# Dot products that read h from SBUF instead of a PSUM copy, and a second PSUM accumulator for the expert sums

### Which function is being tuned?

```python
def peer(h, w_q, keys, u_tab, v_tab):       # xb: a block of 128 tokens of h
    q = (xb @ w_q).reshape(BLOCK, PEER_HEADS, D_QUERY)
    s1 = jnp.einsum('thd,hnd->thn', q[..., :half], keys[0])
    s2 = jnp.einsum('thd,hnd->thn', q[..., half:], keys[1])
...
    sv, pos = lax.top_k(cand, PEER_TOPK)
    eidx = jnp.take_along_axis(cidx, pos, axis=-1)
    g = jax.nn.softmax(sv, axis=-1)
    act = jax.nn.gelu(jnp.einsum('thkd,td->thk', u_tab[eidx], xb), approximate=False)
    wgt = (g * act.astype(jnp.float32)).astype(xb.dtype)
    return jnp.einsum('thk,thkd->td', wgt, v_tab[eidx])
...
        xp = xp + gp2 * peer(hp, *pprm)
        xs = xs + gs2 * peer(hs, *pprm)
```

### What does the change do?

The PSUM copy of h and its semaphore are removed, and the dots read h from its SBUF tile. Where an SBUF h tile is written anew, the writer waits for the dots that read it. The accumulator alternates between slots 0 and 1 of `ps`; TensorE's first matmul of job j waits for the sum of job j-2 to be added. `add_up` moves from tick 2 to tick 10 and stands behind `weigh` in the order of sides.

```diff
--- before.py
+++ after.py
@@ -1416,9 +1416,7 @@
         ss, ms, rt, rstd = (sb(n, [P, 3 * NT]) for n in ("ss", "ms", "rt", "rstd"))
         ps = mem.enter_context(nc.psum_tensor("t_ps", [P, 4, D], F32))
         banks = ps[:].rearrange("p a (b c) -> p (a b) c", b=2)
-        acc, hp = ps[:, 0, :], ps[:, 1, :]
         S = {n: K.sem("t_" + n) for n in (
-            "hp_set",
             "squares", "mean", "root", "rstd", "scaled", "h_done", "turned", "hT_done", "iota_in", "keys_in",
             "q_done", "q_copied", "s_done", "s_copied", "wq_used", "grow_in", "own", "chosen", "over_done", "exp_ready",
             "eid_turned", "eidT_set", "u_used", "gelu_ready", "wgt_ready", "wgt_turned", "cleared", "wz_set", "wz_late", "v_used", "gated", "summed",
@@ -1675,10 +1673,8 @@
 
                 def dot(j, r):
                     n = j * PICKS + r
-                    if r == 0:
-                        dve.wait_ge(S["hp_set"], j + 1)
                     dve.wait_ge(u_in[n % R], 16 * (n // R + 1))
-                    V.scalar_tensor_tensor(uring[:, n % R, :], uring[:, n % R, :], 1.0, hp, ALU.mult, ALU.mult,
+                    V.scalar_tensor_tensor(uring[:, n % R, :], uring[:, n % R, :], 1.0, h_of(j), ALU.mult, ALU.mult,
                                            accum_out=dots[:, j % 2, r:r + 1]).then_inc(S["u_used"], 1)
 
                 def turn_indices(j):
@@ -1694,7 +1690,7 @@
 
                 def add_up(j):
 
-                    yield 2
+                    yield 10
                     i = tile(j)
                     dve.wait_ge(S["v_used"], down_count(j, PICKS))
                     if j == LAST:
@@ -1707,7 +1703,7 @@
                         dve.wait_ge(S["summed"], j)
                     if done_by(POST_SLOT, j + 1):
                         dve.wait_ge(S["mixed"], done_by(POST_SLOT, j + 1))
-                    V.tensor_tensor(y, acc, grow[:], ALU.mult).then_inc(S["gated"], 1)
+                    V.tensor_tensor(y, ps[:, j % 2, :], grow[:], ALU.mult).then_inc(S["gated"], 1)
                     dve.wait_ge(S["gated"], j + 1)
                     V.tensor_tensor(x[:, i, :], x[:, i, :], y, ALU.add).then_inc(S["summed"], 1)
 
@@ -1796,7 +1792,7 @@
                     yield 48
                     invert(n)
                     dve.wait_ge(S["pair_in"], 32 * (PAIRS["keys", i] + 1))
-                    dve.wait_ge(S["hp_set"], i + 3)
+                    dve.wait_ge(S["u_used"], (i + 3) * PICKS)
                     m = own(V.scalar_tensor_tensor(h_of(j), x[:, i, :], rstd[:, n:n + 1], pair[:, 0, :], ALU.mult, ALU.mult))
                     yield 50
                     after_own(m)
@@ -1811,9 +1807,9 @@
                     pass
                 for s in range(JOBS + 1):
                     beside = choices(s) if s < JOBS else iter(())
-                    sides = [Side(add_up(s - 2))] if s >= 2 else []
-                    if s:
-                        sides.append(Side(weigh(s - 1)))
+                    sides = [Side(weigh(s - 1))] if s else []
+                    if s >= 2:
+                        sides.append(Side(add_up(s - 2)))
                     if s == 2:
                         sides.append(Side(pad_glu()))
                     for i in at_slot(POST_SLOT, s):
@@ -1845,19 +1841,10 @@
                     act.wait_ge(S["mean"], n + 1)
                     nc.scalar.activation(rt[:, n:n + 1], ms[:, n:n + 1], ACT.Sqrt).then_inc(S["root"], 1)
 
-                def to_psum(j):
-                    if j < NT:
-                        act.wait_ge(S["h_done"], j + 1)
-                    else:
-                        act.wait_ge(S["h2_done"], j - NT + 1)
-                    nc.scalar.copy(hp, h_of(j)).then_inc(S["hp_set"], 1)
-
                 def spread(j):
 
                     yield 0
                     act.wait_ge(S["u_used"], (j + 1) * PICKS)
-                    if j + 1 < JOBS:
-                        to_psum(j + 1)
                     nc.scalar.activation(gelu[:], dots[:, j % 2, :], ACT.Gelu).then_inc(S["gelu_ready"], 1)
                     yield 3
                     act.wait_ge(S["wgt_turned"], j + 1)
@@ -1934,7 +1921,6 @@
                         nc.scalar.activation(cv[:, k, :], cv[:, k, :], ACT.Silu, bias=b, scale=g).then_inc(S["silu_done"], 1)
                     yield 45
                     act.wait_ge(S["mixed"], i + 1)
-                    act.wait_ge(S["hp_set"], i + 3)
                     square(h_of(j), i, n)
                     yield 47
                     root(n)
@@ -1974,8 +1960,6 @@
                         act.wait_ge(S["s_done"], b)
                         nc.scalar.copy(s01[:, 0, (b - 1) // 2, (b - 1) % 2, :], banks[:, 4 + (b - 1) % 2, 0:P]).then_inc(S["s_copied"], 1)
                 turned(2, 2 * NT)
-                act.wait_ge(S["hT_done"], 2 * NT)
-                to_psum(0)
                 for b in range(NC + 1):
                     if b == 13:
                         Side(exponents(0)).run(0)
@@ -2182,8 +2166,8 @@
                         run_sides(sides, 4 * c)
                         if c == 0:
                             pe.wait_ge(S["wz_set"], 2 * j + 1)
-                            if j:
-                                pe.wait_ge(S["gated"], j)
+                            if j >= 2:
+                                pe.wait_ge(S["summed"], j - 1)
                         if c == 16:
                             pe.wait_ge(S["wz_set"], 2 * j + 2)
                         for a in range(2):
@@ -2194,7 +2178,7 @@
                                 if a == 0:
                                     pe.wait_ge(landed[n % R], 16 * (n // R + 1))
                                 first = (16 * g + c % 16) * 32 + (16 if c < 16 else 0)
-                                last = nc.tensor.matmul(acc[32 * g:32 * g + 32, a * 512:(a + 1) * 512], wz[:, first:first + 32],
+                                last = nc.tensor.matmul(ps[32 * g:32 * g + 32, j % 2, a * 512:(a + 1) * 512], wz[:, first:first + 32],
                                                         ring[:, n % R, a * 512:(a + 1) * 512], start=(c == 0), stop=(c == P // 4 - 1))
                                 if a == 1:
                                     last.then_inc(used, 1)
```

### Where does the old version spend its time?

One profiled execution on the slowest core, in us unless ns is written; L12 is line 12 of the kernel. 1 busy time (PEld: TensorE's weight loads), 2 busy tenths in 40 slices (PEclk: granted clock), 3 DMA queues, 4 the chain that ended last, 5 costly groups with the idle time before them and its releaser, 6 DMA issues. The chain is left out here.

```text
span 4815.4 us, 57064 instructions
## 1 busy us (share of the span) xinstructions
PE 3359.5 (70%) x21920; PEld 1466.1 (30%) x21920; DVE 2734.3 (57%) x6845; ACT 706.1 (15%) x1873; POOL 2437.0 (51%) x2579
## 2 busy tenths in 40 slices
PE   8997688793566676666667667667767756665677
PEld 4544576451000232322133134234412411210011
DVE  1255544279666666664657656566667656556520
ACT  1135332010000022100013103102201300000000
POOL 0000000035776667656657655656566566666775
PEclk9986798896677888788788778888877977877789
DMA  5161001289999999999999999999999999999998
GB/s 212 56 247 44 14 7 43 91 287 357 394 396 393 398 403 395 397 392 387 383 401 391 384 397 369 398 390 388 368 389 394 368 382 397 388 381 389 394 396 355
DMA packets 425937, 1566.76 MB, mean 325 GB/s; under 512 B 50134, under 2 KB 51249, under 8 KB 419137
## 3 DMA queue, kind: packets, MB, share of 16 engines
q0 software_dynamic: 369088, 1342.53, 71.7%
q1 hardware_dynamic: 56280, 220.49, 11.9%
q10 hardware_dynamic: 298, 0.09, 0.0%
HBM read 1559.83 MB, written 3.10 MB: 325 GB/s over the span
## 5 line engine op out<-in xcount | busy, mean ns | idle before, releaser
L2197 PE MATMUL t_ps<-t_vring,t_wz 128*32 128x512 f32 x4864 | 1706.7, 810 | 993.6 <-DMA t_vring<-in_peer_v,t_eidT 980.0
L1681 DVE SCALAR_TENSOR_TENSOR t_uring<-t_uring,t_ps 128x1024 f32<-128x1024 f32 x1280 | 1559.0, 1218 | 1208.7 <-DMA t_uring<-in_peer_u,t_eidx 1163.0
L1558 POOL DMA_INDIRECT t_vring<-in_peer_v,t_eidT x1216 | 1150.6, 946 | 859.5 <-PE t_ps L2197 572.2
L1544 POOL DMA_INDIRECT t_uring<-in_peer_u,t_eidx x1280 | 1217.0, 951 | 560.8 <-issue 299.5
L2197 PEld LDWEIGHTS t_ps<-t_vring,t_wz 128*32 128x32 f32 x4864 | 258.5, 126 | 2187.1 <-DMA t_vring<-in_peer_v,t_eidT 1817.2
L1534 POOL MEMSET t_wz<- 128x2064 f32 x1 | 1.8, 1818 | 905.9 <-POOLq L131 905.9
L1911 ACT ACTIVATE t_early<-ident,vec 128x128 f32<-128x128 f32 x775 | 234.5, 388 | 176.7 <-PE t_ps L2101 173.6
L2083 PE MATMUL t_ps<-t_hT,t_wg 128*128 128x128 f32 x1280 | 179.5, 305 | 60.1 <-DMA t_wg<-in_cv_w_pw 60.1
L2083 PEld LDWEIGHTS t_ps<-t_hT,t_wg 128*128 128x128 f32 x1280 | 171.3, 219 | 112.3 <-issue 108.8
L2101 PE MATMUL t_ps<-t_early 128*128 128x128 f32 x1550 | 193.3, 282 | 6.3 <-PE t_ps L2152 0.9
L2101 PEld LDWEIGHTS t_ps<-t_early 128*128 128x128 f32 x1550 | 182.1, 195 | 42.8 <-issue 42.8
(11 more groups left out here) (368 smaller groups left out, 3684.9 us busy)
## 6 DMA issues: line engine op xcount, KB each, us to landing
t_wq<-in_peer_w_q SPq DMA_DIRECT2D x112, 512.0 KB, 6.8
ev_mod_ring<-in_mod_w SPq DMA_DIRECT2D x48, 1024.0 KB, 9.7
t_wg<-in_cv_w_pw SPq DMA_DIRECT2D x80, 512.0 KB, 7.1
t_uring<-in_peer_u,t_eidx POOLq DMA_INDIRECT x1280, 6.4
t_wq<-in_cv_w_pw SPq DMA_DIRECT2D x40, 512.0 KB, 7.0
t_vring<-in_peer_v,t_eidT POOLq DMA_INDIRECT x1216, 6.5
t_pair<-modrows SPq DMA_DIRECT2D x25, 512.0 KB, 9.7
ev_wring<-in_ab_w_in SPq DMA_DIRECT2D x21, 512.0 KB, 3.5
```

Of the source, the lines that this page charges most:

```text
L1544: pool.indirect_dma_start(uring[:, slot(n), :], None, u_tab, bass.IndirectOffsetOnAxis(ap=eidx[:, s % 2, r:r + 1], axis=0)).then_inc(u_in[ ...
L1558: pool.indirect_dma_start(vring[:, slot(n), :], None, v_tab, index).then_inc(v_in[slot(n)], 16)
L1681: V.scalar_tensor_tensor(uring[:, n % R, :], uring[:, n % R, :], 1.0, hp, ALU.mult, ALU.mult, accum_out=dots[:, j % 2, r:r + 1]).then_inc( ...
L2197: last = nc.tensor.matmul(acc[32 * g:32 * g + 32, a * 512:(a + 1) * 512], wz[:, first:first + 32], ring[:, n % R, a * 512:(a + 1) * 512], ...
```

### How fast was the old version?

| | |
|---|---|
| median of 3 runs | 4805.18 us (4802.06 to 4809.69) |
| profiled execution, own time | 4817.21 us |
| its span | 4815.4 us |
| mean granted TensorE clock | 0.826 |
| PE busy | 3359.5 us (70%) |
| VectorE busy | 2734.3 us (57%) |
| ScalarE busy | 706.1 us (15%) |
| GpSimd busy | 2437.0 us (51%) |
| HBM read | 1559.83 MB, 325 GB/s over the span |

### What did the forecast say?

The prediction took the DMA engines to bound nearly all of the PEER stage, and VectorE job 0. Its sum was 4805 - 23 (job 0) - 5 (boundaries) = 4777 us; it forecast 4778 us, range 4758 to 4800.

### What happened to the run time?

The edit cost 2.9% of the run time.

The changed kernel takes 4948.92 us (median of 8 runs, 4940.71 to 4954.11) against 4807.56 us of the kernel before (8 runs, 4799.08 to 4819.0): a ratio of 1.0292, 95% interval 1.0279 to 1.0305. It is slower by 141 us; 4778 us was forecast.

The account below looks back on a forecast made before the run.

Parts of the forecast that it names:

- in the later jobs VectorE has idle time enough for slower dots: Jobs after job 0: VectorE's idle time was to absorb the longer all-SBUF dots, so no cost was entered for them.
- the disturbance into the DMA writes: Over 3,400 us: all-SBUF dots slow DMA writes into SBUF by 1.5%, 51 us against 28, ending at 4828 us; slower-end chance 0.06.
- The head of the stage: Job 0: first dots start when their rows land, about 958 instead of 991.9 us, 34 us earlier, of which 23 remain.
- VectorE's wait for job 0's exponents: Job 0: ScalarE computes the exponents only behind the score copies, so VectorE would wait, giving back 3 us.
- The slower dots: Job 0's 128 dots reading both inputs from SBUF: at worst 10 us longer, taken as 4 us given back.
- The 4 us for the early gathers' share of the DMA engines: Job 0: early gathers share the DMA engines with the query weights loading then, an estimated 4 us given back.
- VectorE as the limit to the end of job 0: Job 0 from the first dot to its end: VectorE bounds the kernel, busy 39.93 of 40 us.
- The boundaries: Job boundaries: add_up no longer ahead of the weights, 2.4 us each, counting only where the DMA queue runs dry; ten give about 5 us.

### Why was the prediction wrong?

**The main cause.** The changed kernel is 141 us slower because a dot that reads both inputs from SBUF holds up a gather instruction of GpSimd that starts while it runs. With that one part of the change alone (the dots read h from SBUF, and the PSUM copy, the one accumulator and the order at the boundaries stay) the kernel took 4975.71 us, 170 us more than before (ratio 1.0365, 1.0336 to 1.0394). In the changed kernel GpSimd's v and u gathers rose from 946 and 951 ns to 1129 and 1044 ns, 342 us in all, and nearly all of it lies in the 1174 gathers that started within a dot (341.9 us more than 0.94 us each). Before, with h in PSUM, 1092 gathers started within a dot and lost 0.4 us together. The mean granted clock of TensorE fell too, from 0.826 to 0.814, but TensorE was not the limit: its waits for v rows grew from 980 to 1082 us, and the clock was 0.815 as well in the kernel that only made GpSimd later ahead of every gather.

**Late issue is enough to cost the time.** With the dots left on PSUM and GpSimd made later by a small memset ahead of each v gather, about 145 us of lateness cost 66 us; with the memset ahead of every gather, about 285 us cost 121 us. The dots on SBUF alone made the gathers 352 us longer (2719.8 against 2367.6 us busy) and cost 170 us. The cost per us of lateness is 0.46, 0.42 and 0.48. At 0.42 to 0.46, lateness by itself makes 148 to 160 of the 170 us; the rest is as small as the spread of that kernel's four runs (4965.23 to 4987.12 us), and what it is stays open. The part of the lateness that doesn't reach the end is taken up by GpSimd's idle time ahead of the gathers: in the changed kernel it fell by 206 us, most of it in the waits for TensorE to free a v buffer (572.2 to 418.0 us). Between 1700 and 4600 us the DMA engines moved 372 GB/s instead of 389, at a share of 0.98 instead of 1.00, so the rate can fall with the engines nearly always busy. Why the packets themselves last longer when they are issued later wasn't tried.

**The failed step: "in the later jobs VectorE has idle time enough for slower dots".** By this the prediction put the cost of the SBUF dots in the later jobs at nothing; with the dots alone changed, the stretch from the first boundary to the end took 3741.6 us instead of 3596.9, 145 us more. The step looked at VectorE alone. VectorE had the idle time, and the dots got only 7 ns longer. The cost fell on GpSimd, which needs 2 x 1.24 = 2.48 us of a pick while a pick of the kernel before takes 340 to 413 us / 128 = 2.7 to 3.2 us, so it had little room. The prediction gave an end slower than before a chance of 0.06, and put the disturbance into the DMA writes (4828 us), not into the issue of the gathers. The trace of before had the hint. Its timeline has a gather that starts within an all-SBUF add of VectorE:

```profile
2328.00 1.22 DVE L1712 TENSOR_TENSOR x<-x,t_early 128x1024 f32<-128x1024 f32 x1
2328.78 1.26 POOL L1544 DMA_INDIRECT t_uring<-in_peer_u,t_eidx  x1 [0.30 <-issue]
```

That gather was 0.32 us longer than 0.94, and ended 0.94 us after 2329.10, while the add ended at 2329.22: the same law as after the change. In the whole trace of before, 30 gathers started within such a 1024-element instruction with two SBUF inputs, more than 0.14 us ahead of its end, and 27 were held, 15.8 us together. Beside the dots, which read PSUM, gathers took 0.94 us. Priced from that line, a gather that starts at a random point of a 1.22 us dot loses on average half of the dot's length less 0.13 us, and about 1,000 of them started within a dot: an estimate of (1.22 - 0.13) / 2 x 1,000 = 545 us of GpSimd's time, of which 342 us came. That would have been warning enough.

The Trainium skill, SBUF — State Buffer, section "Who interferes with whom", says that a VectorE instruction with two SBUF inputs contends with a GpSimd instruction that reads SBUF, and that one with at most one SBUF input, outside the two-port modes, does not. This case's traces agree: 341.9 us against 0.4 us on gathers that started within a dot. The gathers name a table of indices in SBUF as their input; no run here shows which of GpSimd's accesses is the one held.

**The head of the stage: right in kind, half in size.** The prediction said that job 0's dots would start when their rows land instead of waiting for the PSUM copy, 34 us earlier, and that 23 us would be left. With only job 0's dots on SBUF the first dot started 34.9 us earlier, and the kernel took 4790.34 us, 15 us less than before (ratio 0.9973, 0.9959 to 0.9988); 12 us stood at the first boundary. Two terms were too small. VectorE's wait for job 0's exponents was put at 3 us and was 12.0 us. The slower dots were put at 4 us; they were hardly slower (1219 ns on average), but 135 gathers of that stretch took 46 us more than 0.94 us each, and VectorE's waits for rows grew from 5.6 to 14.5 us. With the dots alone changed, and the first dot still behind the copy, job 0 took 276.2 us from first gather to first boundary against 266.5, about 10 us more. So 34.9 - 12.0 - 10 = 13 us, and 12 were measured. The 4 us for the early gathers' share of the DMA engines can't be told apart in this. The prediction also took VectorE as the limit to the end of job 0 from one stretch of 40 us, in which the DMA share was 1.00 as well; in the last 40 us before the boundary (1180 to 1220) VectorE was busy 33.8 us.

**The boundaries: seen where it was expected, not in the time.** Five us were expected from taking add_up out of the way of the weights. This wasn't tried by itself; what can be compared is the changed kernel and the one with the dots alone changed. TensorE's pause between the sums of two jobs fell from 8.4 us with the dots alone changed to 6.5 us on average over eight boundaries. In the 40 us around each of nine boundaries, the DMA share falls short of 1.00 by 11.6 us in sum with the dots alone changed, and by 5.6 us in the changed kernel (5.2 us in the kernel before, so the SBUF dots had made these stretches worse). But from the first boundary to the end the changed kernel took 4940.9 - 1193.9 = 3747.0 us in its profile, and the other 4963.4 - 1221.8 = 3741.6 us. The 27 us between the medians of the two are mostly the head: from first gather to first boundary 276.2 against 252.5 us. A gain of 5 us is smaller than the spread of the runs and stays open.

### What carries over to other kernels?

Before an operand of a VectorE instruction is moved from PSUM to SBUF, ask what GpSimd is doing at that time, and compare the durations of GpSimd's instructions that start within VectorE's all-SBUF instructions with those that start within others: the instruction on VectorE shows next to no cost of its own (7 ns here). A PSUM copy that looks like an extra step (1.0 us of ScalarE per job) can be what keeps the issue of gathers on time. A wait at the head of a stage can be removed by itself; here job 0 alone on SBUF keeps a gain of 15 us, with gathers held in job 0 alone.

### What did the runs show of the hardware?

- A gather on GpSimd that starts within a VectorE instruction with two SBUF inputs is held until about 0.13 us before that instruction's end (1049 of the 1070 gathers that started more than 0.14 us ahead of a dot's end), by up to 1.1 us behind a dot of 1.23 us. The 21 others started within 0.05 us of the dot's start and ran their 0.94 us unhindered, as did one that started 0.02 us before the dot.
- The instruction that holds is no faster than the one that doesn't: the dot took 1225 ns for 1024 elements from two SBUF inputs, and 1218 ns from SBUF and PSUM.
- Lateness of the issue shows in the DMA queue's own packet time: 3453 us in sum before, 3515 us with GpSimd merely later, at the same bytes.
